# Layer two of block 1: each VectorE modulation chunk moved from ahead of the eviction wait to behind the post-processing of a projection chunk

## The chip, the cores and the metric

One NeuronCore of one Trainium2 chip runs the whole kernel. The metric is device microseconds (us) of one execution. Five engines run beside each other and meet only at semaphores: TensorE (PE; its weight loads are listed as PEld), VectorE (DVE), ScalarE (ACT), GpSimd (POOL) and SyncE (SP), which here issues the weight loads from HBM.

## The reference, cut to what matters

Two blocks follow each other, each of two layers, on 256 tokens of width 1024. A layer of the first block normalizes the tokens and a context of 256 more, modulates them, projects them to 3344 columns (`w_in`), and feeds the column groups to three mixers. The column groups need work of their own before the mixers:

```
mod = silu(c) @ w_ada[l] + b_ada[l]                    # modulation, both blocks
xn  = rms_norm(x, g) * (1 + sc) + sh
(au, av, az, bq, bk, bv, bz, cq, ck, cv, co, cz, cg) = split(xn @ w_in)
q, k = rope(rms_norm(bq, g_q)), rope(rms_norm(bk, g_k))
va   = layer_norm(gelu(av)); ua = gelu(au) ; za = silu(az)
gates = log_sigmoid(cg + b_gates); ... sigmoid(co), silu(cz), silu(bz)
```

The second block's layers take modulations too, `silu(c_2) @ w_ada_2[i] + b_ada_2[i]`, of 6 x 1024 columns each. They depend on `c_2` alone, so they can be made any time before the second block. Layer two of block 1 is where the kernel makes seven of the twelve 512-column chunks of `mod` for the second block's first layer (chunks 3 to 9, called `ada2` in the code).

## The kernel before, in words

Each engine runs a program of its own, written out by hand; what crosses engines is a counted semaphore. All weights pass through a ring of six slots of 1 MB in SBUF (`RING = 6`). SP issues the loads in one fixed order, an item (half a chunk) into a slot once the item six before it has been released. In layer two of block 1 the order is, for k = 0 to 6: two items of projection chunk k (`win`), two items of modulation chunk k + 3 (`ada2`). So the items of `win` k wait for the modulation items of k - 2, and the items of modulation k wait for `win` k - 1; an item that can't be issued holds all behind it.

TensorE projects the seven column chunks of `CHUNKS` in turn (lines 2730 to 2747, the products themselves at L2528). Each token tile of 128 rows is a unit into one of four PSUM banks; two tiles are latent tokens, two are context. In layer two a chunk has four units, or two where the context needs none of its columns (chunks 2, 3 and 6). Behind chunk k > 0 it calls `ada(1)` (L2445): a wait until VectorE has released both items of modulation chunk k - 1 (`dve_freed`), then eight products of width 1 that turn the row sums into columns (L2452). Behind chunk 6 it does so twice. TensorE takes its instructions in order, so chunk k + 1 of the projection can't start before these eight products.

ScalarE copies each unit out of PSUM (L1684) and does the tables' part of the post-processing. VectorE does the rest of it in `post` (L2078): for chunk 0 the gates and a silu, for chunk 1 nothing, for chunk 2 the norm of queries and keys with the rotation (`qk_norm`, L2009 to 2042), for chunk 3 a silu and the gelu, for chunk 4 a layer norm, for chunk 5 a scaling, copies and a sigmoid, for chunk 6 nothing.

VectorE also makes the modulation chunks. `ada` (L1898) runs one `tensor_scalar` (L1889) and seven `scalar_tensor_tensor` (L1891) on 128 x 512, the first four on the chunk's first ring item and the other four on its second; the last of each four releases the item. Then `ada_cols` (L1906) waits for TensorE's eight products of the chunk before and adds the bias to them (the `M<-ps,VD` addition). The loop of `block1` (L2223) calls it for chunk k ahead of its wait for the evictions of chunk k. For k = 6 a second `ada_cols` follows, with a memset (L2229) that lets TensorE leave the projections.

Of the kernel before, what the change touches and what calls it, by code (L numbers as in the profile page):

```python
# [64 lines left out]
MODS_BEHIND = ({0: (('ada', 0, 4), ('ada', 0, 5)), 1: (('ada', 1, 0),), 2: (('ada', 1, 1), ('ada', 1, 2)), 3: (('ada', 1, 3),), 4: (('ada', 1, 4), ('ada', 1, 5))},  # L65
               {0: (('ada2', 0, 3),), 1: (('ada2', 0, 4),), 2: (('ada2', 0, 5),), 3: (('ada2', 0, 6),), 4: (('ada2', 0, 7),), 5: (('ada2', 0, 8),), 6: (('ada2', 0, 9),)})
# [66 lines left out]
def build(nc, A, out):  # L133

    es = ExitStack()
    with es:
# [74 lines left out]
        def bank(b, lo=0, hi=512):  # L211
            return ps[:, b * 512 + lo:b * 512 + hi]
# [105 lines left out]
        for n, it in enumerate(flat):  # L318
            kind = it[0]
# [1515 lines left out]
        def _(dve):  # L1835
# [3 lines left out]
            def link(ins):  # L1839
                ins.then_inc(S("chain_dve"), 1)  # L1840
                dve.wait_ge(S("chain_dve"), c.up("chain_dve"))

            def to(name, ins):

                ins.then_inc(S(name), 1)
                dve.wait_ge(S(name), c.up(name))
# [4 lines left out]
            def ts(out_, a, s1, s2=None, op0=ALU.mult, op1=ALU.add):  # L1851
                return v.tensor_scalar(out_, a, s1, s2, op0, op1) if s2 is not None else \
                    v.tensor_scalar(out_, a, s1, None, op0)
# [4 lines left out]
            def from_pe():  # L1858
                dve.wait_ge(S("p2d"), c.up("p2d"))
# [16 lines left out]
            def ada_ops(kind, l, ch):  # L1876

                b_ = c.up("ada_dve") % 2
                sides = ((0, 0), (1, 8)) if kind == "ada" else ((0, 16),)
                for half in range(2):  # L1880
                    n = index[(kind, l, ch * 512, ch * 512 + 512, half)]
                    item_ready(dve, n)
                    w = slot(n).rearrange("p (k n) -> p k n", k=4)
                    for kk in range(4):
                        k = half * 4 + kk
                        for s, col in sides:
                            o, sc = acc[:, b_, s, :], silu_c[:, col + k:col + k + 1]
                            if k == 0:
                                ins = v.tensor_scalar(o, w[:, kk, :], sc, None, ALU.mult)  # L1889
                            else:  # L1890
                                ins = v.scalar_tensor_tensor(o, w[:, kk, :], sc, o, ALU.mult, ALU.add)  # L1891
                            if (kk, s) != (3, len(sides) - 1):
                                link(ins)
                                yield
                    to("dve_freed", ins)
                    yield

            def ada(kind, l, ch):  # L1898

                for _ in ada_ops(kind, l, ch):  # L1900
                    pass
                ada_cols()
                a = c.up("ada") - 1
                pending.append((kind, l, ch, a, bank(6 + a % 2, 0, 8)))

            def ada_cols():  # L1906
                if pending:
                    kind, l, ch, a, b = pending.pop()
                    dve.wait_ge(S("ada_cols"), a + 1)
                    src = b.rearrange("p (s j) -> p s j", s=2)  # L1910
                    if kind == "ada":
                        link(tt(M1[:, l, :, 4 * ch:4 * ch + 4], src,
                                rows(VB[:, l * 24 + 4 * ch:l * 24 + 4 * ch + 4], 2), ALU.add))
                    else:
                        link(tt(M2[:, l, 4 * ch:4 * ch + 4], src[:, 0, :],
                                VD[:, l * 48 + 4 * ch:l * 48 + 4 * ch + 4], ALU.add))

            def ada_copy(l, ch):

                a = ada_index(l, ch)  # L1920
                dve.wait_ge(S("ada_used"), 2 * a + 2)
                to("ada_rows_sb", v.tensor_copy(ada_copy_at(a), ada_rows_at(a)))
# [60 lines left out]
            def silu_part(lo, hi, tiles, w, sigmoid=False):  # L1983

                to("d2a", v.memset(gtmp[:, 0:1], 0.0))
                n = len(tiles)
                x = P[:, tiles[0]:tiles[0] + n, lo:hi]
                e = w[:, 0:n * (hi - lo)].rearrange("p (t n) -> p t n", t=n)
                from_act()
                link(ts(x if sigmoid else e, e, 0.5, 0.5))  # L1990
                if not sigmoid:
                    link(tt(x, x, e, ALU.mult))

            def gelu_part(tiles):

                n = len(tiles)
                x = P[:, tiles[0]:tiles[0] + n, 0:512]
                e = Ef[:, 0:n * 512].rearrange("p (t n) -> p t n", t=n)
                link(tt(e, x, x, ALU.mult))
                link(ts(e, e, 0.044715, 1.0))  # L2000
                to("d2a", tt(e, e, x, ALU.mult))
                from_act()
                link(ts(e, e, 0.5, 0.5))
                link(tt(x, x, e, ALU.mult))
# [39 lines left out]
            def gates(l):  # L2044

                g = gtmp.rearrange("p (t n) -> p t n", t=T)
                link(tt(g, P[:, :, CG:CG + 16], rows(BG[:, l, :], T), ALU.add))
                g5 = gtmp.rearrange("p (a b d f h) -> p a b d f h", a=2, b=2, d=2, f=2)
                for f, dst in ((0, LI), (1, LF)):
                    o = dst.rearrange("p (d a b h) -> p d a b h", d=2, a=2, b=2)  # L2050
                    for b in range(2):
                        link(v.tensor_copy(o[:, 0, :, b, :], g5[:, :, b, 0, f, :]))
                        link(v.tensor_copy(o[:, 1, :, b, :], g5[:, :, 1 - b, 1, f, :]))
                to("d2a", v.scalar_tensor_tensor(BB[:, 0:32], LF, -1.0, LF, ALU.mult, ALU.max))
                from_act()
                link(v.scalar_tensor_tensor(LF, LF, 0.0, BB[:, 0:32], ALU.min, ALU.subtract))
# [21 lines left out]
            def post(l, ci, L):  # L2078
                if ci == 0:
                    gates(l)  # L2080
                    silu_part(CZ, CZ + 256, L, Ef)
                elif ci == 2:
                    qk_norm(l)
                elif ci == 3:
                    silu_part(AZ, AZ + 256, L, Ef)
                    for t in range(0, len(L), 2):
                        gelu_part(L[t:t + 2])
                elif ci == 4:
                    layer_norm_v(L)
                elif ci == 5:  # L2090

                    link(ts(P[:, :, CK:CV], P[:, :, CK:CV], 0.125))
                    for t in range(T):
                        link(v.tensor_copy(VX[:, t, :, 0:64], P[:, t, CV:CO].rearrange("p (h d) -> p h d", h=4)))
                        link(v.memset(VX[:, t, :, 64:65], 1.0))
                    silu_part(CO, CO + 256, L, Ef, sigmoid=True)
# [120 lines left out]
            def block1(l):  # L2217
# [3 lines left out]
                else:  # L2221
                    norm(range(T), lambda s: A1[:, l, s, :], lambda s: M1[:, l, s, 0:8])
                for k, (lo, hi) in enumerate(CHUNKS):  # L2223
                    for kind, layer, ch in MODS_BEHIND[l].get(k, ()) if l == 1 else ():
                        ada(kind, layer, ch)
                    units = 4 if (l == 0 or CTX_LAST[k]) else 2
                    if k == 6 and l == 1:
                        ada_cols()
                        to("d2p", v.memset(gtmp[:, 0:1], 0.0))  # L2229
                    before = [[it[1:] for it in MODS_BEHIND[0].get(k - n, ())] if l == 0 else [] for n in (1, 2)]  # L2230
                    for it in before[0]:
                        ada_copy(*it)
                    dve.wait_ge(S("evict"), c.up("evict", units))
                    if before[1]:
                        ada_sums(3 + k, before[1])
                    if k == 6 and l == 0:
                        mods("ada", 1)
                        to("d2p", v.memset(gtmp[:, 0:1], 0.0))
                    if l == 0 and k == 0:
                        dve.wait_ge(S("rows_in"), 16 * ROWS_EARLY)  # L2240
                        link(ts(GQK[:, :, 0:64], GQK[:, :, 0:64], 0.125))
                    if l == 0 and k == 5:
                        dve.wait_ge(S("rows_late"), 16 * ROWS_LATE)
                        to("gains", ts(G2[:, 0:4:2], G2[:, 0:4:2], 0.125))
                    if k < 6:
                        post(l, k, L)

                from_pe()
                link(v.tensor_copy(BB, bank(7, 0, 64)))
# [637 lines left out]
```

## Time and profile before

| | |
|---|---|
| median of 3 runs | 1719.9 us (1708.89 to 1721.32) |
| the profiled execution | 1723.63 us |
| its span, first to last instruction | 1721.8 us |
| TensorE busy in the span | 1559.4 us (91%) |
| VectorE busy | 1006.2 us (58%) |
| ScalarE busy | 682.6 us (40%) |
| mean granted TensorE clock | 0.918 |
| projections of layer two, block 1 | 424.46 to 551.09 us of the span |

All places below are microseconds from the start of the span. The chain of waits goes back from the last instruction and names at each moment what the end hung on. A timeline lists an engine's instructions in order of time, equal neighbours merged, with the idle time before them and what ended it. The granted clock is 1.00 at 2.4 GHz and 0.50 at 1.2 GHz.

### The profile page before, as it was taken

To read this page: it belongs to the slowest core of one execution; us is meant where nothing else is said; L and a number is where in the kernel's file an instruction comes from. 1 tells how busy PE (TensorE), PEld (TensorE's weight loads), DVE (VectorE), ACT (ScalarE), POOL (GpSimd) and SP (SyncE) were. 2 spreads that over 40 slices of the span, in tenths; PEclk is the share of its full clock that TensorE was granted. 3 is DMA by queue.
4 is the path that set the end of the run, shared out by engine and by line. 5 is a ranking of instruction groups with operands and counts; after the bars stand their busy time and mean duration, and the time that the engine had idled before them with its cause. 6 is when DMAs were issued, how large, how long until landed. Compare 5 with 4: busy or idle time off the path is not lost.

```text
span 1721.8 us, 19030 instructions
## 1 busy us (share of the span) xinstructions
PE 1559.4 (91%) x7325; PEld 1144.0 (66%) x7325; DVE 1006.2 (58%) x1575; ACT 682.6 (40%) x1083; POOL 171.9 (10%) x194
## 2 busy tenths in 40 slices
PE   5999977888999687999989998979999898979998
PEld 2777852655655363887778877557887776567886
DVE  2348365733384653776477755457776463257776
ACT  3302137212122423563036611136664665246663
POOL 1657520000000102000110010000000000000000
PEclk8999988889999768999899988989999898989999
DMA  9656502002567213775566653059886340068882
GB/s 343 214 164 243 176 20 97 28 1 98 181 224 258 70 61 113 217 256 173 147 185 232 226 151 111 0 183 305 294 296 219 122 147 1 0 208 290 300 302 98
DMA packets 186471, 290.70 MB, mean 169 GB/s; under 512 B 13739, under 2 KB 95115, under 8 KB 186380
## 3 DMA queue, kind: packets, MB, share of 16 engines
q1 hardware_dynamic: 172080, 273.56, 46.6%
q0 software_dynamic: 13200, 13.03, 3.4%
q10 hardware_dynamic: 1100, 2.89, 0.5%
q8 instruction: 58, 0.95, 0.2%
q14 instruction: 33, 0.27, 0.0%
HBM read 287.96 MB, written 1.49 MB: 168 GB/s over the span
## 4 chain that ended last, share of the span: by engine, by line
PE 78%; DVE 12%; ACT 5%; DMA 2%; issue 2%; SPq 1%; DVEq 0%; ACTq 0%
PE ps L1127 33%; PE ps L2528 15%; PE ps L2436 3%; PE ps L2546 2%; PE ps L2547 2%; PE ps L2548 2%; PE ps L1309 2%; DVE small L2104 2%; DMA ring<-in_w_ada 2%; DVE P L1849 2%; PE ps L1290 1%; PE ps L1298 1%; DVE acc L1007 1%; ACT ps L1741 1%; PE ps L2598 1%
## 5 line engine op out<-in xcount | busy, mean ns | idle before, releaser
L1127 PE MATMUL ps<-WB,YP 128*128 128x512 f32 x1152 | 275.5, 399 | 4.7 <-DVE WB L1849 4.7
L1127 PEld LDWEIGHTS ps<-WB,YP 128*128 128x128 f32 x1152 | 218.0, 191 | 54.5 <-issue 3.8
L1849 DVE TENSOR_TENSOR WP<-ring,WP 128x2048 fp32r<-128x2048 f32 x96 | 218.8, 2290 | 50.1 <-ACT WP L694 49.8
L1127 PE MATMUL ps<-WP,XP 128*128 128x512 f32 x960 | 233.2, 396 | 9.5 <-DVE WP L1849 9.5
L1127 PEld LDWEIGHTS ps<-WP,XP 128*128 128x128 f32 x960 | 178.8, 189 | 47.2 <-DVE WP L1849 10.6
L694 ACT ACTIVATE WP<-ring 128x2048 fp32r<-128x2048 f32 x96 | 183.3, 1914 | 38.1 <-PE ps L1127 38.1
L1849 DVE TENSOR_TENSOR WB<-ring,WB 128x512 fp32r<-128x512 f32 x192 | 127.9, 690 | 86.5 <-ACT WB L611 84.6
L2528 PE MATMUL ps<-ring,XT 128*128 128x512 f32 (+3 forms) x448 | 168.4, 533 | 4.5 <-ACT XT L1657 3.3
L2528 PEld LDWEIGHTS ps<-ring,XT 128*128 128x128 f32 x448 | 88.0, 206 | 75.9 <-issue 65.9
L611 ACT ACTIVATE WB<-ring 128x512 fp32r<-128x512 f32 x192 | 114.1, 627 | 56.8 <-PE ps L1127 56.8
L1891 DVE SCALAR_TENSOR_TENSOR acc<-ring,silu_c,acc 128x512 f32<-128x512 f32 x168 | 126.0, 750 | 4.5
L1127 PE MATMUL ps<-WP,HP 128*128 128x512 f32 x480 | 115.6, 393 | 4.2 <-DVE HP L1849 4.2
L2104 DVE TENSOR_REDUCE small<-ps 128x2 f32<-128x256 f32 (+2 forms) x84 | 60.3, 717 | 81.5 <-PE ps L1323 57.8
L1127 PEld LDWEIGHTS ps<-WP,HP 128*128 128x128 f32 x480 | 90.8, 189 | 23.5 <-DVE WP L1849 4.6
L1684 ACT ACTIVATE P<-ps 128x512 f32<-128x512 f32 (+3 forms) x66 | 35.2, 545 | 174.9 <-PE ps L2548 89.5
L2546 PE MATMUL ps<-WH,XH 128*128 128x512 f32 (+1 forms) x224 | 85.4, 381 | 1.9 <-DVE XL L1849 1.9
L2547 PE MATMUL ps<-WL,XH 128*128 128x512 f32 (+1 forms) x224 | 84.7, 378 | 0.0
L2548 PE MATMUL ps<-WH,XL 128*128 128x512 f32 (+1 forms) x224 | 84.6, 378 | 0.0
L1849 DVE TENSOR_TENSOR E<-ps,GR 128x512 f32<-128x512 f32 x20 | 13.8, 692 | 115.0 <-PE ps L2528 115.0
L664 ACT ACTIVATE E<-ps 128x768 f32<-128x768 f32 x24 | 19.5, 811 | 148.6 <-PE ps L1302 148.6
L1536 POOL TENSOR_TENSOR WL<-ring,WH 128x512 fp32r<-128x512 f32 (+1 forms) x56 | 76.5, 1367 | 0.0
L2436 PE MATMUL ps<-K,P 128*128 128x128 f32 x224 | 38.6, 331 | 27.7 <-ACT P L1620 10.3
(346 smaller groups left out, 2233.3 us busy)
## 6 DMA issues: line engine op xcount, KB each, us to landing
ring<-in_w_ada SPq DMA_DIRECT2D x72, 1024.0 KB, 7.7
ring<-in_a_w_in SPq DMA_DIRECT2D x36, 1024.0 KB, 5.2
ring<-in_w_gate SPq DMA_DIRECT2D x64, 512.0 KB, 4.8
ring<-in_w_up SPq DMA_DIRECT2D x64, 512.0 KB, 6.0
ring<-in_w_down SPq DMA_DIRECT2D x32, 1024.0 KB, 7.0
ring<-in_w_in SPq DMA_DIRECT2D x24, 1024.0 KB, 9.7
ring<-in_b_w_in SPq DMA_DIRECT2D x12, 1024.0 KB, 5.2
ring<-in_w_out SPq DMA_DIRECT2D x8, 1024.0 KB, 5.2
```

The costliest lines, as they stand in the source:

```text
L611: s_.activation(block_slot(q)[:, 0], w, ACT.Copy).then_inc(S("b_hi"), 1)
L694: s_.activation(WP[:, (m + 1) % CONV, 0], slot(first + m), ACT.Copy).then_inc(S("w_hi"), 1)
L1127: ins = mm(dst, x(a), w(b), start=(start and n == 0), stop=(stop_ and n == 2))
L1536: nc.gpsimd.tensor_tensor(lo, w, hi.bitcast(F32), ALU.subtract).then_inc(S("win_lo"), 1)
L1849: return v.tensor_tensor(out_, a, b, op)
L1891: ins = v.scalar_tensor_tensor(o, w[:, kk, :], sc, o, ALU.mult, ALU.add)
L2104: ins = v.tensor_reduce(o[n], src, AX.X, ALU.max, negate=True)
L2436: return nc.tensor.transpose(o, i, ident[0:n, 0:n])
L2528: ins = mm(b[:, 0:hi - lo], lhs(half * kk + k, t), w[:, k, lo:hi], start=(half == 0 and k == 0), stop=(half == len(its) - 1 and k == kk - 1))
L2546: mm(b, XH[:, k, cols], hi, start=(k == 0), stop=False)
L2547: mm(b, XH[:, k, cols], lo, start=False, stop=False)
L2548: ins = mm(b, XL[:, k, cols], hi, start=False, stop=(k == KB - 1))
```

## The change

The call of `ada` moves, in layer two only. For k = 0 to 5 it stands behind `post` of chunk k, where it stood ahead of the wait for the evictions of chunk k. For k = 6, which has no post-processing, it stays ahead of that wait. The order of the loads, TensorE's program and ScalarE's are untouched; so are the numbers of instructions on every engine.

```
                 for k, (lo, hi) in enumerate(CHUNKS):
-                    for kind, layer, ch in MODS_BEHIND[l].get(k, ()) if l == 1 else ():
-                        ada(kind, layer, ch)
+                    if k == 6 and l == 1:
+                        ada(*MODS_BEHIND[1][6][0])
                     units = 4 if (l == 0 or CTX_LAST[k]) else 2
                     if k == 6 and l == 1:
                         ada_cols()
...
                     if k < 6:
                         post(l, k, L)
+                        if l == 1:
+                            ada(*MODS_BEHIND[1][k][0])
```

## Rows read from the trace of the kernel before

**Rows 1.** The chain of waits in the stage: start, us, what.
```profile
424.46 38.00 PE ps L2528 x128
...
477.87 13.84 PE ps L2528 x32
491.71 0.79 PE ps L2452 x8
492.49 20.75 PE ps L2528 x64
...
535.56 13.84 PE ps L2528 x32
549.40 1.69 PE ps L2452 x16
```

**Rows 2.** A stretch: us, busy of PE, PEld, DVE, ACT, POOL, clock, DMA, GB/s.
```profile
477.00:491.70 14.70, 14.70 (x44) 7.05 (x42) 12.45 (x25) 2.80 (x4) 0.00 (x0) 1.00 0.79 286
```

**Rows 3.** ScalarE's timeline: start, us, instruction, idle before.
```profile
477.12 0.60 ACT L1684 ACTIVATE P<-ps 128x512 f32<-128x512 f32 x1 [6.27 <-PE ps L2528]
```

**Rows 4.** VectorE's timeline, chunks 0 to 2.
```profile
442.35 0.22 DVE L1849 TENSOR_TENSOR small<-P,BG 128x64 f32<-128x64 f32 x1 [12.09 <-ACT P L1684]
...
449.58 0.49 DVE L1889 TENSOR_SCALAR acc<-ring,silu_c 128x512 f32<-128x512 f32 x1
450.10 5.48 DVE L1891 SCALAR_TENSOR_TENSOR acc<-ring,silu_c,acc 128x512 f32<-128x512 f32 x7
...
468.00 0.49 DVE L1889 TENSOR_SCALAR acc<-ring,silu_c 128x512 f32<-128x512 f32 x1 [4.49 <-DMA ring<-in_w_ada]
...
477.97 0.16 DVE L1849 TENSOR_TENSOR M<-ps,VD 128x4 f32<-128x4 f32 x1 [3.98 <-PE ps L2452]
478.17 0.29 DVE L1849 TENSOR_TENSOR E<-P 128x128 f32<-128x128 f32 x1
```

**Rows 5.** VectorE's timeline, chunks 3 to 5.
```profile
495.86 0.49 DVE L1889 TENSOR_SCALAR acc<-ring,silu_c 128x512 f32<-128x512 f32 x1
...
502.12 0.06 DVE L1985 MEMSET small<- 128x1 f32 x1
...
510.53 0.49 DVE L1889 TENSOR_SCALAR acc<-ring,silu_c 128x512 f32<-128x512 f32 x1
...
516.76 0.87 DVE L2063 TENSOR_REDUCE small<-P 128x4 f32<-128x256 f32 x2
...
522.23 0.49 DVE L1889 TENSOR_SCALAR acc<-ring,silu_c 128x512 f32<-128x512 f32 x1
...
535.86 0.69 DVE L1853 TENSOR_SCALAR P<-P 128x1024 f32<-128x1024 f32 x1
...
539.98 0.49 DVE L1889 TENSOR_SCALAR acc<-ring,silu_c 128x512 f32<-128x512 f32 x1 [0.27 <-DMA ring<-in_w_ada]
```

**Rows 6.** SP's queue: start, us, loads issued.
```profile
498.74 3.52 SPq L313 DMA_DIRECT2D ring<-in_w_in  x2
...
534.80 15.55 SPq L313 DMA_DIRECT2D ring<-in_w_ada  x6
```

**Rows 7.** The loads at L313 from 420 to 552 us.
```profile
DMA to landing us min/median/max: 4.9/7.6/12.9
```

**Rows 8.** TensorE's timeline: restarts behind idle time.
```profile
358.61 3.74 PE L2528 MATMUL ps<-ring,XT 128*128 128x512 f32 x4 [0.69 <-ACT XT L1684]
...
424.46 38.00 PE L2528 MATMUL ps<-ring,XT 128*128 128x16 f32 x128 [3.26 <-ACT XT L1657]
```

**Rows 9.** Stretches around restarts, columns as in group 2.
```profile
362.00:363.00 1.00, 1.00 (x3) 0.38 (x2) 0.00 (x0) 0.00 (x0) 0.00 (x0) 0.91 0.00 0
424.00:426.00 2.00, 1.54 (x8) 1.57 (x8) 1.93 (x4) 0.29 (x1) 0.00 (x0) 0.50 0.00 0
437.00:438.00 1.00, 1.00 (x6) 0.78 (x5) 0.00 (x0) 0.00 (x0) 0.00 (x0) 0.86 0.00 0
553.00:554.00 1.00, 1.00 (x8) 0.94 (x7) 0.00 (x0) 0.89 (x4) 0.00 (x0) 0.66 1.05 406
```

More of the change, by code:

```diff
@@ L2223, in block1 @@
                 for k, (lo, hi) in enumerate(CHUNKS):
-                    for kind, layer, ch in MODS_BEHIND[l].get(k, ()) if l == 1 else ():
-                        ada(kind, layer, ch)
+                    if k == 6 and l == 1:
+                        ada(*MODS_BEHIND[1][6][0])
                     units = 4 if (l == 0 or CTX_LAST[k]) else 2
@@ L2246, in block1 @@
                         post(l, k, L)
+                        if l == 1:
+                            ada(*MODS_BEHIND[1][k][0])
                 from_pe()
```

## The prediction

> **What bounds the kernel now.** The chain of waits comes first. From 424.46 to 551.09 it stays on TensorE: a chunk of projections, eight small products of a modulation chunk, the next chunk, and no other engine in between [rows 1]. The reader is to see that each piece starts where the one before it ends: chunk 3 of the projections runs from 477.87 for 13.84 us, the eight products from 491.71 for 0.79, chunk 4 from 492.49; the same small piece of 0.79 stands behind chunks 1 to 5, five in all. The table of stretches says the same in another way: from 477.0 TensorE is busy for all of 14.70 us, at a granted clock of 1.00, which is 2.4 GHz [rows 2]. So in this stage time can be won only from TensorE's own work, and the change takes none of that away. It can be lost as soon as TensorE has to wait.
>
> The timelines of VectorE and ScalarE show how much room there is before it waits. VectorE idles often, 12.09, 4.49 and 3.98 us before the rows shown [rows 4]; those waits are ahead of the work that TensorE will ask for, and cost nothing.
>
> **What the change can give.** Post-processing may start earlier. For chunk 2, the long one, ScalarE's last eviction ends at 477.12 + 0.60 = 477.72 [rows 3], and VectorE starts at 478.17, held by the 0.16 us addition at 477.97 that waits for TensorE's small products [rows 4]. Without that wait the start is about 477.8: 0.4 us won on VectorE, none on TensorE.
>
> **What the change costs, chunk by chunk.** The release that TensorE waits for behind chunk k + 1 now comes after evictions, `post` and `ada` of chunk k. `ada` is 450.10 + 5.48 - 449.58 = 6.0 us [rows 4]; its length and its eight instructions stay. What counts is where its end falls against the end of projection chunk k + 1.
>
> k = 0: `post` 442.35 to 449.58, `ada` to 455.6 [rows 4]; chunk 1 ends at 424.46 + 38.00 = 462.46 [rows 1]. In time by 7 us.
>
> k = 1: no `post`; the evictions end 0.6 us behind that end, so `ada` runs from 463.1 to 469.1. Chunk 2 ends at 477.08, the small piece ahead of 477.87 [rows 1]. In time by 8 us.
>
> k = 2: `qk_norm` takes from 478.17 [rows 4] to 495.86 [rows 5], 17.7 us, longer than chunk 3 of the projections (13.84). From 477.8 it ends at 495.5, and `ada` runs to 501.5. TensorE is through with chunk 3 at 491.71 [rows 1] and stands **9.8 us**. Before, this chunk was made from 468.00 [rows 4], so nothing stood. Behind the waiting products are queued all units of chunk 4; ScalarE's evictions and VectorE's `post` of chunk 4 wait for these.
>
> A load is late next. The items of `win` 4 go into the slots of this modulation chunk. SP can issue them when VectorE releases those: after four of eight instructions, at 498.4, and at 501.5. Before, they left earlier, and the row at 498.74 was `win` 5 [rows 6]. A load that starts on an empty queue took 534.80 to 539.98, 5.2 us, from its issue [rows 6] to the VectorE instruction that waited for it [rows 5]; the stage's least is 4.9, its median, with loads queued behind each other, 7.6 [rows 7]. The queue is empty here, since the modulation items of chunk 3 left at 477 and nothing can leave until 498.4. I take 5.2: the first half is there at 503.6, the second by 506.7. TensorE's products take it to 502.3 at full clock, to 503.1 at half; so chunk 4 starts on the load, at about 503.7 instead of 492.49: **+11.2 us**. From 4.9 it would be +10.8, from 7.6 it would be +13.6. The second half is wanted after half of chunk 4's first unit. That unit is 256 wide; chunk 4 has two of them over the two 512-wide ones that chunk 3 has, so one takes (20.75 - 13.84) / 2 = 3.5 us [rows 1], and half of it at half clock 3.5 again: wanted at 507.2, just behind its landing.
>
> The Trainium skill, "DMA: Bandwidth & Descriptors", section "Anatomy of one DMA — SWDGE (gpsimd) path", fits a transfer as 2.0 us plus its bytes at 436 GB/s, which gives an estimate of 4.4 us for 1 MB. By that the load would not be late by more than 0.5 us and the sum below would come to some 14.0. The fit is for transfers that GpSimd issues, SP issues these, and the measured 4.9 to 5.2 us decide.
>
> The wait also costs the clock. Behind an idle 3.26 us at 424.46 [rows 8] the granted clock is 0.50 [rows 9], so 10 us will take it down too. How soon it is back differs. At 358.61 products 512 wide start [rows 8], and at 362.1 the clock is full again (0.91 over the microsecond from 362) [rows 9], 3.5 us later. Behind 424.46 the products are 16 wide at first and it is back only at 437.3 (0.86 over the microsecond from 437) [rows 9], 12.8 us later. At half clock half the time is lost: 1.8 us and 6.4 us are the bounds. Chunk 4 starts with 256-wide products, without gaps, nearer to the first: **+2.0 us**.
>
> k = 3: `post` 502.12 to 510.53 [rows 5], 8.4 us, now from 501.8, then `ada` to 516.2. Chunk 4 ends at 492.49 + 20.75 + 13.2 = 526.4. In time by 10. `win` 5 can leave at 513.1 and 516.2 and is there by 522; in time by 4.
>
> k = 4: evictions 0.65, `post` 516.76 to 522.23, 5.5, `ada` 6.0: 12.2 us, against 20.75 + 0.79 of TensorE. In time by 9.
>
> k = 5 and 6: let 0 be the end of chunk 5, before at 535.56 - 0.79 = 534.77 [rows 1]. Evictions end at 0.65, `post` takes 535.86 to 539.7 (the load wait of 0.27 off), 3.9 us [rows 5], to 4.6. Then two `ada` in a row, of k = 5 to 10.6 and, after the addition, of k = 6 from 10.8 to 16.9. TensorE has eight products, chunk 6 and eight products: 0.79 + 13.84 + 0.85 = 15.4. It stands until 16.9 for the last eight, which before followed at once. Behind them stand the additions and the memset that end the stage, so the stage ends **1.6 us** later still (bounds 1.4 and 2.0, since two rows of `ada` could differ by a few tenths).
>
> The items released later are not wanted soon: those of the next modulation chunk are used only in the attention, tens of microseconds on.
>
> **Sum.** 11.2 + 2.0 + 1.6 = 14.8 us; bounds 10.8 + 1.8 + 1.4 = 14.0 and 13.6 + 6.4 + 2.0 = 22.0. Behind the stage the chain passes through engines that all wait for its end, so nothing takes it back. Against the profiled execution, 1723.6, this gives 1738.4. That execution lies 3.7 us above the median of the runs, so on the median I say 1719.9 + 14.8 = **1734.7 us**, 0.86% slower. About 1%, here 17 us, is what a measurement of this kernel can tell from no change, and the forecast falls short of it.
>
> **Rivals.**
>
> *The clock stays down.* If chunk 4 starts like the 12.8 us behind 424.46, 6.4 us are lost instead of 2.0: 19.2 us, 1739.1. For it: the restart begins with eight products of width 1. Against it: they fill less than 2 us, and full products follow.
>
> *The load comes late.* If `win` 4 takes the median 7.6 us, chunk 4 starts 13.6 us late and waits once more for the second half, about 2 us: 11.2 becomes 15.6, in all 19.2 us, 1739.1. For it: modulation items are issued right behind it and share the DMA engines. Against it: they are behind it in the same queue.
>
> *Not slower.* One mechanism: the clock's falls behind the stage. At 553 the clock falls in the middle of work, to 0.66 over that microsecond [rows 9], and where such a fall begins may shift when all that follows starts 15 us later. A fall of 3.5 us costs 1.8, so eight fewer falls of that length pay for the change: 1720. For it: the same program ran in 1708.9 and in 1723.6 us. Against it: all eight would have to go the same way.
>
> *It does not do what it says.* If something hid TensorE's wait, the change would leave 1720. The only cover would be `qk_norm` ending ahead of chunk 3, and the rows have 17.7 against 13.8 us.
>
> **How the numbers follow.** Forecast (14 to 17 us more) 0.56; the clock 0.18; the late load 0.16; not slower 0.08, of which 0.02 faster by over 1%; no effect 0.02. Within 1% is 0.56 + 0.06 + 0.02 = 0.64, slower 0.18 + 0.16 = 0.34, faster 0.02. The likeliest case's own range is 1733.9 to 1737; with the two slower cases it goes to 1719.9 + 22 = 1742, and the single runs before lie from 11 below to 4 above their median. To hold the case of a median that lies as the lower runs do I go 10 below the likeliest range, and 3 above the highest case: 1724 to 1745. What is left out is most of "not slower" and runs beyond both bounds together.
>
> **What would show it.** TensorE idle near 9.8 us ahead of an L2452 product group at 491.7, ended by L1891 on VectorE; a short further wait of chunk 4 for `in_w_in`; clock 0.50 in the first 3 to 4 us of chunk 4; a second wait of some 1.5 us ahead of the last L2452 group; no wait behind chunks 1, 2, 4 and 5. It is wrong if the first wait is missing or much below 9 us, if a `win` load other than 4 is waited for, or if the part behind the stage is not as long as before.

## The result and the profile after

The changed kernel takes 1739.9 us in the median of five runs (1727.14 to 1741.33), the kernel before 1721.32 (1708.89 to 1721.70). The ratio is 1.0123, with a 95% interval of 1.0080 to 1.0165. It is slower, by a little more than the 0.86% forecast; 1739.9 lies inside the range of 1724 to 1745 and above 1734.7. Ratios and intervals here and below leave out a run that is more than 1.5% above the fastest of its kernel.

The execution that was profiled after the change is the lowest of the five, 1727.14 us (span 1725.3), so the two spans must not be subtracted. What can be compared is the stage itself. TensorE's timeline of the changed kernel there (start, us, instruction; lines of the file stand two further down than before, L2454 are the small products, L2530 the projections):

```profile
460.20 0.95 PE L2454 MATMUL ps<-K,acc 128*128 128x1 f32 x8
...
499.47 1.87 PE L2454 MATMUL ps<-K,acc 128*128 128x1 f32 x8 [9.86 <-DVE acc L1891]
501.71 22.77 PE L2530 MATMUL ps<-ring,XT 128*128 128x256 f32 x64 [0.37 <-DMA ring<-in_w_in]
524.32 0.95 PE L2454 MATMUL ps<-K,acc 128*128 128x1 f32 x8
...
560.48 0.95 PE L2454 MATMUL ps<-K,acc 128*128 128x1 f32 x8
562.93 1.31 PE L2454 MATMUL ps<-K,acc 128*128 128x1 f32 x8 [1.51 <-DVE acc L1891]
564.70 1.03 PE L2751 MATMUL ps<-small,K 128*128 128x16 f32 x4 [0.45 <-DVE small L2229]
...
572.24 1.16 PE L2767 MATMUL ps<-P,E 128*128 128x128 f32 x8 [0.85 <-DVE E L2255]
```

The same timeline of the kernel before, at the places not shown so far:

```profile
462.29 0.95 PE L2452 MATMUL ps<-K,acc 128*128 128x1 f32 x8
...
492.35 20.89 PE L2528 MATMUL ps<-ring,XT 128*128 128x256 f32 x64
513.08 0.95 PE L2452 MATMUL ps<-K,acc 128*128 128x1 f32 x8
...
549.24 1.84 PE L2452 MATMUL ps<-K,acc 128*128 128x1 f32 x16
551.53 0.62 PE L2749 MATMUL ps<-small,K 128*128 128x16 f32 x4 [0.45 <-DVE small L2229]
...
558.03 1.16 PE L2765 MATMUL ps<-P,E 128*128 128x128 f32 x8 [0.85 <-DVE E L2253]
```

The reader is to see two new waits for VectorE's L1891, of 9.86 and 1.51 us, a short one of 0.37 us for a load, and nothing else that the kernel before doesn't have. I measure the stage from the first small products, behind chunk 1, to the first product of the gating (L2765, now L2767): 558.03 - 462.29 = 95.74 us before, 572.24 - 460.20 = 112.04 after, 16.3 more. Step by step, each from its start to the next:

| from the first small products | before | after | more | predicted |
|---|---|---|---|---|
| to the start of chunk 4 | 30.06 | 41.51 | 11.45 | 11.2 |
| chunk 4, to the next small products | 20.73 | 22.61 | 1.88 | 2.0 |
| to the small products behind chunk 6 | 36.16 | 36.16 | 0.00 | 0 |
| to the gate products | 2.29 | 4.22 | 1.93 | 1.6 |
| to the gating | 6.50 | 7.54 | 1.04 | not foreseen |

VectorE's timeline shows where the first wait comes from. `qk_norm` starts behind the eviction, 8.45 us of idle time before it, and the modulation chunk, which stood ahead of it [rows 4], starts at 493.42:

```profile
461.08 0.48 DVE L1889 TENSOR_SCALAR acc<-ring,silu_c 128x512 f32<-128x512 f32 x1 [7.67 <-ACT P L1684]
...
475.72 0.29 DVE L1849 TENSOR_TENSOR E<-P 128x128 f32<-128x128 f32 x1 [8.45 <-ACT P L1684]
...
493.42 0.49 DVE L1889 TENSOR_SCALAR acc<-ring,silu_c 128x512 f32<-128x512 f32 x1
493.94 5.47 DVE L1891 SCALAR_TENSOR_TENSOR acc<-ring,silu_c,acc 128x512 f32<-128x512 f32 x7
```

In the chain of waits the stage was TensorE alone before [rows 1]. Now `qk_norm` and half of the modulation chunk stand in it, and then the load of chunk 4's weights, 5.29 us from its issue to the end of the wait:

```profile
491.24 0.84 DVE P L1849
...
495.51 0.76 DVE acc L1891
496.29 5.29 DMA ring<-in_w_in
501.71 22.77 PE ps L2530 x64
```

Stretches of the changed kernel (us, busy time of PE, PEld, DVE, ACT and POOL with counts, granted clock, DMA share, GB/s), the whole stage and its two parts at 1.2 GHz:

```profile
460.20:572.24 112.04, 99.00 (x315) 57.62 (x313) 66.45 (x122) 20.73 (x36) 0.02 (x1) 0.91 0.64 222
491.90:505.50 13.60, 5.66 (x17) 4.75 (x18) 11.57 (x20) 1.19 (x2) 0.00 (x0) 0.50 0.60 203
563.60:570.40 6.80, 6.35 (x31) 6.27 (x31) 0.64 (x4) 2.85 (x7) 0.00 (x0) 0.50 1.05 396
```

Before, the clock was down inside this stretch for 3.4 us only, 553.3 to 556.7:

```profile
462.29:558.03 95.74, 94.44 (x315) 54.14 (x313) 60.67 (x114) 20.40 (x36) 0.23 (x1) 0.98 0.70 248
553.30:556.70 3.40, 3.40 (x18) 3.40 (x18) 0.00 (x0) 2.84 (x9) 0.00 (x0) 0.50 1.05 398
```

### The profile page after: what moved, and what is told of

It reads as the page before. It is cut to its first block, busy times and chain, and to the rows that moved or that the text cites. A ratio compares the mean times of both kernels' runs of the same rounds, so it can differ in the third digit from the quotient of the medians.

```text
span 1725.3 us, 19030 instructions
## 1 busy us (share of the span) xinstructions
PE 1548.6 (90%) x7325; PEld 1134.0 (66%) x7325; DVE 1009.3 (59%) x1575; ACT 683.0 (40%) x1083; POOL 172.7 (10%) x194
## 4 chain that ended last, share of the span: by engine, by line
PE 75%; DVE 14%; ACT 5%; DMA 2%; issue 2%; SPq 1%; POOL 0%; DVEq 0%; ACTq 0%
PE ps L1127 33%; PE ps L2530 14%; PE ps L2438 3%; PE ps L2548 2%; PE ps L2550 2%; PE ps L2549 2%; DVE P L1849 2%; DVE small L2104 2%; DVE acc L1891 2%; PE ps L1309 2%; DMA ring<-in_w_ada 2%; PE ps L1290 1%; ACT ps L1741 1%; PE ps L1298 1%; DVE acc L1007 1%
## 5 line engine op out<-in xcount | busy, mean ns | idle before, releaser
L1127 PE MATMUL ps<-WB,YP 128*128 128x512 f32 x1152 | 275.3, 399 | 4.7 <-DVE WB L1849 4.7
L1127 PEld LDWEIGHTS ps<-WB,YP 128*128 128x128 f32 x1152 | 217.8, 191 | 54.5 <-issue 3.8
L1849 DVE TENSOR_TENSOR WP<-ring,WP 128x2048 fp32r<-128x2048 f32 x96 | 218.8, 2290 | 50.1 <-ACT WP L694 49.8
L1127 PE MATMUL ps<-WP,XP 128*128 128x512 f32 x960 | 233.2, 396 | 9.5 <-DVE WP L1849 9.5
L1127 PEld LDWEIGHTS ps<-WP,XP 128*128 128x128 f32 x960 | 178.8, 189 | 47.3 <-DVE WP L1849 10.6
L1849 DVE TENSOR_TENSOR WB<-ring,WB 128x512 fp32r<-128x512 f32 x192 | 128.0, 690 | 86.2 <-ACT WB L611 84.3
L2530 PE MATMUL ps<-ring,XT 128*128 128x512 f32 (+3 forms) x448 | 167.8, 532 | 4.9 <-ACT XT L1657 3.3
L2530 PEld LDWEIGHTS ps<-ring,XT 128*128 128x128 f32 x448 | 88.1, 207 | 76.3 <-issue 66.0
L1891 DVE SCALAR_TENSOR_TENSOR acc<-ring,silu_c,acc 128x512 f32<-128x512 f32 x168 | 126.0, 750 | 4.5
L1127 PE MATMUL ps<-WP,HP 128*128 128x512 f32 x480 | 115.6, 393 | 4.2 <-DVE HP L1849 4.2
L1127 PEld LDWEIGHTS ps<-WP,HP 128*128 128x128 f32 x480 | 90.7, 189 | 23.5 <-DVE WP L1849 4.6
L1849 DVE TENSOR_TENSOR E<-ps,GR 128x512 f32<-128x512 f32 x20 | 13.8, 692 | 114.3 <-PE ps L2530 114.3
L664 ACT ACTIVATE E<-ps 128x768 f32<-128x768 f32 x24 | 19.5, 811 | 140.9 <-PE ps L1302 140.9
L2438 PE MATMUL ps<-K,P 128*128 128x128 f32 x224 | 38.6, 331 | 29.7 <-ACT P L1620 10.3
```

Source lines behind the costliest of these rows:

```text
L1127: ins = mm(dst, x(a), w(b), start=(start and n == 0), stop=(stop_ and n == 2))
L1849: return v.tensor_tensor(out_, a, b, op)
L2438: return nc.tensor.transpose(o, i, ident[0:n, 0:n])
L2530: ins = mm(b[:, 0:hi - lo], lhs(half * kk + k, t), w[:, k, lo:hi], start=(half == 0 and k == 0), stop=(half == len(its) - 1 and k == kk - 1))
```

## The experiments

The theory: all of the loss lies in the stage, in two waits of TensorE, one behind chunk 3 (`qk_norm` with the modulation chunk behind it, then the load that hangs on it, then the restart at 1.2 GHz) and one at the end (two modulation chunks in a row). The rivals: each moved chunk adds a share; a second cost behind the stage; the load or the evictions set the wait. The stage, measured as above, and the times:

| kernel | stage, us | against 95.74 | ratio of times, interval |
|---|---|---|---|
| before, again (e9) | 95.94 | +0.2 | one run |
| changed | 112.04 | +16.3 | 1.0123 (1.0080 to 1.0165) |
| changed, again (e1) | 112.03 | +16.3 | 1.0099 (1.0063 to 1.0134) |
| only chunk 2 behind (e2) | 109.27 | +13.5 | 1.0107 (1.0073 to 1.0141) |
| all but chunk 2 behind (e3) | 98.76 | +3.0 | 1.0056 (1.0027 to 1.0085) |
| the same, again (e10) | 98.76 | +3.0 | 1.0024 (0.9994 to 1.0053) |
| all but 2 and 5 behind (e4) | 95.96 | +0.2 | 1.0009 (0.9980 to 1.0037) |
| changed, `qk_norm` cut (e5) | 106.05 | +10.3 | one run |
| before, `qk_norm` cut (e6) | 95.96 | +0.2 | one run |
| changed, wait filled (e7) | 112.67 | +16.9 | 1.0113 (1.0063 to 1.0163) |
| last columns off the path (e8) | 92.87 | -2.9 | 0.9991 (0.9952 to 1.0030) |

**The changed kernel again.** No edit.

> The changed kernel as it is, once more, for a second profile and more times. Theory (the cost lies in the stage): the wait of TensorE behind chunk 3 is 9.9 us again, chunk 4 takes 22 to 23 us, the last products of the stage wait 1.5 us, and from the start of the stage to its end 15 to 16 us are added; what the single runs add to that or take off lies behind the stage, in stretches at 1.2 GHz, with no new wait for a load. Rival (a second cost behind the stage): attention or the output projection shows a wait of some us for a load or for VectorE that the kernel before doesn't have, in each profile. Time: 1735 to 1741 by the first with the clock's scatter, 1738 to 1742 in all runs by the rival.

The wait is 9.85 us, the one at the end 1.50, the stage 112.03, and chunk 4 takes 23.1 us, just over what was expected. No wait for a load is listed ahead of chunk 4 this time: it starts 41.05 us behind the first small products, as soon as the eight before it are through. Behind the stage the list of waits has the same groups as before, the largest of them 19.5 us in ten waits for L1849 in both, and no new one for a load. The times missed the expectation downwards: 1732.4 us in the median, where 1735 to 1741 was expected; the kernel before, run beside it, was lower too, with a median of 1715.7. The ratio is 1.0099 this time. Both intervals hold 1 + 16.3 / 1720 = 1.0095.

**Which chunk costs.** The loop with a set of the chunks that are made behind; the diff shows e2, and e3 has (0, 1, 3, 4, 5) in place of (2,), e4 (0, 1, 3, 4):

```
-                    if k == 6 and l == 1:
-                        ada(*MODS_BEHIND[1][6][0])
+                    if l == 1 and k not in (2,):
+                        ada(*MODS_BEHIND[1][k][0])
...
-                        if l == 1:
+                        if l == 1 and k in (2,):
                             ada(*MODS_BEHIND[1][k][0])
```

> Only the modulation chunk of projection chunk 2 is made behind its post-processing; the other six stay ahead of the eviction wait. Theory: the first wait (9.9 us), the late load and the slow restart stay, about 13 us; the wait at the end of the stage goes, since chunk 5's modulation is ready early. So about 1.5 to 3 us less than the whole change: ratio to before 1.007 to 1.009. Rival (each moved chunk adds its share): two thirds or more of the cost goes with the five others, ratio below 1.004.

> The modulation chunk of projection chunk 2 stays ahead of the eviction wait; chunks 0, 1, 3, 4 and 5 are made behind. Theory: TensorE waits nowhere behind chunks 1 to 5, only some 1.5 us ahead of the last eight products, and the stage is 2 to 3 us longer than before: ratio 1.001 to 1.002. Rival (each moved chunk adds its share, or later loads arrive late): 8 us or more, ratio above 1.004.

> As the run without chunk 2, and chunk 5's modulation ahead of the eviction wait too; chunks 0, 1, 3 and 4 are made behind. Theory: no wait of TensorE is left in the stage, which is as long as before to 0.3 us: ratio 1.000. Rival (the end of the stage costs whatever the order, or VectorE's order matters elsewhere): still 2 us or more in the stage.

Only chunk 2 behind: the wait of 9.90 us stands, the last products run as one group again, and the stage is 13.5 us longer.

```profile
505.67 1.87 PE L2454 MATMUL ps<-K,acc 128*128 128x1 f32 x8 [9.90 <-DVE acc L1891]
...
566.72 1.84 PE L2454 MATMUL ps<-K,acc 128*128 128x1 f32 x16
```

All but chunk 2: the first wait is gone, the one at the end, 1.51 us, stays with all that follows it, 3.0 us. Without chunk 5 as well 0.2 us is left, no more than between the two profiles of the kernel before. So 13.5 + 3.0 = 16.5 makes up the whole 16.3, and chunks 0, 1, 3 and 4 cost nothing. The share theory expected two thirds on the five others and falls. In e2 and e3 the time missed the expectation upwards (1.0107 for 1.007 to 1.009, 1.0056 for 1.001 to 1.002); e10 and e9 look at that.

**The excess of e3.** The same kernel, and the kernel before, each once more.

> All but chunk 2 behind, once more, because its stage was 3.0 us longer and its time 4.6 to 14.6 us. Theory (the excess is the clock's scatter behind the stage): ratio 1.000 to 1.004 or an interval that holds 1.002, and a stage of 98.8 us again. Rival (this order pays a second time behind the stage): ratio 1.005 to 1.007 again with an interval above 1.003, and a stretch behind the stage that is longer than in every profile of the orders without this end.

> The kernel before as it is, for a second profile of it. Theory (what differs behind the stage is where TensorE's clock falls, and that differs from run to run): the stage from the end of chunk 1 to the gate products is 95.7 to 96.0 us again, while the time from the start to the end of chunk 1, and the mixer of block 2, differ from the first profile by several us, as much as the time at 1.2 GHz in them explains. Rival (the kernel before has fixed times there, and the changed orders lengthen them): both as in the first profile to 1 us.

The second measurement of the same kernel gives 1.0024, with an interval that holds 1.0017, which 3.0 us would be; the stage is 98.76 again. The kernel before in its second profile has the same stage to 0.2 us and is elsewhere not what it was: the stage starts at 470.36, 8.1 us later. The stretch from the first product of block 2's mixer at L1127 to the first one of the experts there, in the first profile and then in the new one (columns as above):

```profile
688.97:1151.30 462.33, 431.39 (x2205) 341.02 (x2205) 287.28 (x479) 170.67 (x290) 28.30 (x41) 0.91 0.53 167
```

```profile
698.85:1147.58 448.73, 418.37 (x2204) 330.88 (x2205) 287.34 (x479) 170.67 (x290) 28.28 (x41) 0.94 0.55 172
```

The same program takes 13.6 us more or less there, with VectorE's and ScalarE's busy times alike to 0.1 us and the granted clock at 0.91 or 0.94. As an estimate from these rows, 462.33 x 0.09 is 41.6 us of full-speed time missing and 448.73 x 0.06 is 26.9, a difference of 14.7 beside the 13.6 (the clock is rounded to a hundredth). This is why the stage decides here and single times do not. From the gating to the last instruction the kernel before takes 1163.8 and 1152.1 us in its two profiles, e3 1163.0 and e10 1156.3. Over all twelve profiles it is 1146.1 to 1163.8 in the six without the late end and 1152.4 to 1163.0 in the six with it, so the rival, a longer stretch behind the late end than in every other order, falls. Whether an order of the stage prefers one of these patterns behind it can't be told from one or two profiles of each, and stays open.

**Is the wait the length of `qk_norm`?** The rotation is left out in layer two, in the changed order and in the order before:

```
-                    if t >= 2:
+                    if t >= 2 and l == 0:
                         cos = K[:, K_COS + 64 * (t - 2):K_COS + 64 * (t - 1)]
```

> The changed order, with the rotation of the queries and keys left out in layer two (eight VectorE instructions of qk_norm, 5.6 us; what is computed there is not rotated). Theory (TensorE waits for the end of qk_norm plus the modulation chunk): the wait behind chunk 3 falls by the same 5.6 us, from 9.9 to 4.3; chunk 4 still starts at 1.2 GHz and takes 22 to 23 us; from the end of chunk 1 to the gate products behind the stage 112.0 becomes 106.4 us. Rival (the wait is set by evictions or by the load alone): it stays near 9.9 us, or chunk 4 starts less than 4 us earlier.

> The order before, with the same rotation left out in layer two. Theory: qk_norm lies beside TensorE's work there, so nothing changes: no wait of TensorE in the stage, and 95.7 us from the end of chunk 1 to the gate products, within 0.3. Rival (VectorE's length is on the path before too): some 5 us less.

The wait falls to 4.31 us, by 5.55, and the stage by 6.0. In the order before the same cut leaves the stage at 95.96 us, where the two profiles of the kernel before have 95.74 and 95.94. So `qk_norm` was free beside TensorE before, and what is cut from it now comes off the wait one to one.

```profile
504.92 1.86 PE L2454 MATMUL ps<-K,acc 128*128 128x1 f32 x8 [4.31 <-DVE acc L1891]
506.93 22.31 PE L2530 MATMUL ps<-ring,XT 128*128 128x256 f32 x64
```

**Is the rest of it the clock?** TensorE gets work that is thrown away for the time of the wait:

```
+                    if l == 1 and k == 3:
+                        for j in range(11):
+                            mm(bank(4), ident, XT[:, j % KB, :], start=True, stop=True)
                     if l == 1 and k > 0:
                         ada(1)
```

> The changed order, and TensorE fills its wait behind chunk 3 with eleven products 512 wide into a bank that nothing reads (9.5 us at full clock; added work that is thrown away). Theory (the clock costs chunk 4 some 2 us, the load sets its start): the clock stays at 1.00, chunk 4 starts where it did, held by the load of its weights for about 1 us, and takes 20.8 instead of 22.8 to 23.2 us; 112.0 becomes about 110 us. Rival (chunk 4 is long because the second half of its weights lands late): it takes 22.8 us with the clock at 1.00, or waits inside.

The added products ran for 9.6 us and VectorE was then 0.41 us late. Chunk 4 started no earlier, 41.35 us behind the first small products where it had been 41.51, held by its load for 1.03 us. This is as expected. The wait of another 0.51 us inside chunk 4, for the second half of the load, is what the rival had said. That chunk 4 would be short again did not come true: the clock held through the added products and fell afterwards, 0.6 us into chunk 4.

```profile
498.24 9.60 PE L2747 MATMUL ps<-XT,K 128*128 128x512 f32 x22
508.25 1.05 PE L2454 MATMUL ps<-K,acc 128*128 128x1 f32 x8 [0.41 <-DVE acc L1891]
510.33 3.17 PE L2530 MATMUL ps<-ring,XT 128*128 128x256 f32 x8 [1.03 <-DMA ring<-in_w_in]
514.02 21.01 PE L2530 MATMUL ps<-ring,XT 128*128 128x256 f32 x56 [0.51 <-DMA ring<-in_w_in]
```

```profile
498.30:507.80 9.50, 9.50 (x23) 3.93 (x21) 8.98 (x16) 1.88 (x2) 0.00 (x0) 1.00 0.15 37
508.20:510.90 2.70, 1.62 (x11) 1.51 (x12) 1.76 (x5) 0.63 (x1) 0.00 (x0) 1.00 1.02 325
510.90:517.80 6.90, 6.39 (x16) 4.58 (x15) 5.53 (x7) 1.06 (x1) 0.00 (x0) 0.51 1.05 396
```

So chunk 4 took 534.87 - 510.33 = 24.5 us instead of the 20.8 expected. The 20.73 us of the kernel before, 0.5 of waiting, and half of the 6.39 us of work at 1.2 GHz, 3.2, make 24.4. The excess of chunk 4 is the clock's here too, but for the 0.5, and filling the wait did not save it.

The end of the stage came out otherwise than in the changed kernel. The wait ahead of the last eight products is the same, 1.50 us:

```profile
571.02 0.95 PE L2454 MATMUL ps<-K,acc 128*128 128x1 f32 x8
...
573.47 1.05 PE L2454 MATMUL ps<-K,acc 128*128 128x1 f32 x8 [1.50 <-DVE acc L1891]
...
581.65 1.16 PE L2770 MATMUL ps<-P,E 128*128 128x128 f32 x8 [0.85 <-DVE E L2255]
```

But the eight products behind it took 1.05 us where they had taken 1.31, and the clock was down only from 575.8 to 579.1, 3.3 us, no longer than in the kernel before. From the small products behind chunk 6 to the gating it took 10.63 us, 1.8 more than the 8.79 before, where the changed kernel took 11.76.

**A version without the end.** The end of the stage is serial in the kernel before too: 16 small products, two additions, a memset. From the order before, I put the columns of the last but one chunk ahead of projection chunk 6, those of the last one into TensorE's idle time behind the first products of the gating (into another bank), and let VectorE's memset go without them:

```
-                    if l == 1 and k > 0:
-                        ada(1)
-                    if l == 1 and k == 6:
-                        ada(1)
+                    if l == 1 and 0 < k < 6:
+                        ada(1)
+                    if l == 1 and k == 5:
+                        ada(1)
...
                 tp(bank(7, 64, 192)[0:32, :], Z).then_inc(S("p2d"), 1)
+                if l == 1:
+                    pe.wait_ge(S("evict"), c.at("proj"))
+                    ada(1, to=bank(3, 0, 8))
...
                     if k == 6 and l == 1:
-                        ada_cols()
+                        pending[-1] = pending[-1][:4] + (bank(3, 0, 8),)
                         to("d2p", v.memset(gtmp[:, 0:1], 0.0))
...
                 link(v.tensor_copy(MX, ZA))
+                if l == 1:
+                    ada_cols()
```

> The order before, with one thing taken from what the end of the stage showed: the columns of the last but one modulation chunk are made ahead of projection chunk 6, those of the last one later, in TensorE's idle time behind the gate products, and VectorE lets TensorE leave the stage without waiting for either. Theory (both lie on the chain, with the additions behind them): the stage is 1.3 us shorter, and a little more if TensorE's clock no longer falls there; 95.7 becomes 93 to 94.5 us, ratio 0.998 to 1.000. Rival (the next wait ends last anyway, on VectorE's gates): 95.5 us or more.

```profile
544.92 13.98 PE L2530 MATMUL ps<-ring,XT 128*128 128x512 f32 x32
558.74 0.51 PE L2751 MATMUL ps<-small,K 128*128 128x16 f32 x4
...
563.77 1.16 PE L2767 MATMUL ps<-P,E 128*128 128x128 f32 x8 [0.85 <-DVE E L2253]
564.77 0.27 PE L2438 MATMUL ps<-K,small 128*32 128x128 f32 x1
564.88 0.95 PE L2454 MATMUL ps<-K,acc 128*128 128x1 f32 x8
```

```profile
470.90:563.77 92.87, 91.97 (x307) 51.47 (x305) 60.52 (x113) 19.59 (x36) 0.00 (x0) 1.00 0.68 240
```

The gate products follow the projections without a wait, the clock stays at 1.00 to the gating, and the stage is 92.87 us, a little under what was expected: 2.9 less than before, 19.2 less than changed. Of the 2.9, an estimate of 1.7 is half of the 3.4 us at 1.2 GHz that the kernel before has there. The small products that went behind the gating run in a wait that is there anyway. By its stage this order beats both; by time it is 0.9991 with an interval that holds 1, so a gain over the kernel before is shown in the stage and not in the whole.

## Why the prediction was right, and where it was short

*The bound.* Right. TensorE had no idle time to give back in the stage, and e4 shows that the order of VectorE's work is worth 0.2 us as long as no wait comes of it.

*Chunks 0, 1, 3 and 4 cost nothing.* Right: TensorE waits for none of them in any profile, 36.16 us from the end of chunk 4 to that of chunk 6 before and after.

*The wait behind chunk 3.* Predicted 9.8 us, measured 9.86; e5 shows the share of `qk_norm`, where 5.6 us cut took 5.55 off the wait. That the modulation chunk's 6.0 us follow is read from VectorE's timeline; no run shortens it.

*The load.* Predicted 5.2 us from its issue and a start of chunk 4 11.2 us later; measured 5.29 and 11.45. The queue's median of 7.6 [rows 7], the rival's figure, did not come up; SP had issued nothing since two loads at 475.02 when it issued this one at 496.29. The Trainium skill, "DMA: Bandwidth & Descriptors", section "Anatomy of one DMA — SWDGE (gpsimd) path", has a fit for transfers that GpSimd issues, from which 4.4 us is an estimate for 1 MB; the trace has 5.29 for this one, which SP issues, and the measurement decides. The load itself costs little, though: 0.37 us of waiting here, none listed in e1 and e2, where chunk 4 starts 10.99 and 11.19 us later than before. The rest of the 11.2 is the wait, and the eight products at 1.2 GHz behind it, 1.87 us for 0.95, under which the load lands. The forecast that the second half comes just in time was too fine to hold in all runs: e7 shows 0.51 us of waiting for it.

*The clock in chunk 4.* Predicted 2.0 us, measured 1.88, and 2.3 and 2.2 in e1 and e2. It was up again 3.8 us behind chunk 4's start (501.71 to 505.5), as behind 358.61 [rows 8, 9], not 12.8. The rival of the slow clock falls.

*The end of the stage.* The step that was too small: 1.6 us predicted, 3.0 measured (e3 and e10 alone, 98.76 - 95.74). The wait itself was right, 1.51 us (the prediction's own line, 16.9 - 15.4, is 1.5; it wrote 1.6). What I left out is the clock behind it: it was down for 6.8 us (563.6 to 570.4), where it was down for 3.4 before. Products from 563.6 on run at half speed toward the gating, which makes 0.4 us up to the gate products and 1.0 behind them. I priced the clock behind the long wait and not behind the short one. With that term the sum is 16.2 us instead of 14.8, and the stages give 16.3. The wait alone does not set this cost: e7 has the same wait, a fall of 3.3 us, and 1.8 us at the end instead of 3.0, which is nearly the prediction's sum. What decides how long the clock stays down there is not shown.

*"Within 1%" as likeliest.* The first measurement is past it, at 1.23%, and 1739.9 us is above the likeliest case's own range of 1733.9 to 1737. It lies next to the 1739.1 of two rivals, the slow clock and the late load, and that is chance: the traces of the changed kernel have neither. The stage's 16.3 us are 0.95% and would have stayed within 1%. The medians have 18.6 us in the first measurement and 16.7 in the second. What lies between is of the size by which the clock behind the stage moves the same program (13.6 us in the mixer of block 2 alone), and the intervals hold 0.95% both times. That the remaining 2 us are scatter follows from that and from the equal stages; it was not shown by itself.

*"Not slower", and "no effect".* Both fall. The mechanism of the first, the clock's falls behind the stage, is real and of the size said: the profiled execution of the changed kernel lost only 3.5 us against the profiled one before. Over the runs it did not pay for the change.

*A sign of being wrong that can't be read.* The prediction would have counted it against itself if the part behind the stage were not as long as before. From the gating to the last instruction it is 1153.1 us after and 1163.8 before, 10.7 less. But the kernel before has 1152.1 us there in e9, so its own two profiles differ by 11.7, and the sign says nothing either way. The same holds for "nothing takes it back" behind the stage: the waits listed there are the same to about a microsecond each, but a single execution can win or lose most of the 16.3 us.

## What to carry to other kernels

Where one engine is busy without a gap, moving another engine's work later wins nothing by itself (e4: 0.2 us); what is to be checked is each release that the busy engine waits for, and the longest piece now standing ahead of it (here 17.7 us of `qk_norm` and 6.0 of the modulation chunk against 13.8 us of projections decided, two modulation chunks in a row cost 3.0 us at the end, and the four other chunks moved at no cost). A release that is late also makes late what the released buffer is loaded with. And a stop of 1.5 us among small products cost about its own length again in the clock in five profiles, and 0.3 us in e7: price each wait with its restart, and compare stages between fixed instructions where single times scatter more than the effect.

## What the runs showed that was not expected

Keeping TensorE busy through a wait did not keep its clock. In e7 it worked at 1.00 to 507.8, had 1.4 us of idle time with eight width-1 products between, and fell at 510.9 while chunk 4 was already running; it was then at 1.2 GHz for 6.9 us, no less than with a bare wait of 4.31 us (e5, 503.0 to 509.8). The Trainium skill, "TensorE: Matmul & The Clock Gate", section "HAM oscillation — how this bites in real kernels", advises, for thin matmuls that wait for a load at every step, to reorder the loop so that TensorE works through without the wait and its clock stays up. e8 agrees: the wait ahead of the gate products and the small products there were taken out, and the clock stayed at 1.00 to the gating (which of the two did it is not shown). e7 shows that filling most of a wait is not the same.

And the kernel before took 1700.9 to 1723.5 us in the 28 of its 30 runs beside e1 to e4 that the ratios count, with mean granted clocks from 0.936 to 0.920, the two shortest runs at the two highest. That spread, 22.6 us, is more than the change cost, and the granted clock goes with it.
